# Issuing the twelve products of a chunk in another order

## The chip, the core and the metric

One core of one Trainium2 chip runs the whole program as one launch. The metric is the device time of that launch in microseconds. The time before is the median of three runs, 3394.32 us (3393.74 to 3398.85).

## The reference

The reference is one token stream of 256 tokens by 2048 features that passes through three blocks. What matters here is that nearly all of its work is fp32 matrix products with large weights: the input projections, the two branch outputs and the output projection of the first block; the input projection, the output projection, a gated feed-forward layer (2048 to 5632 and back) and a gated side input in the second; projections, an output projection and a convolved gated feed-forward layer (2048 to 5504 and back) in the third.

```
h = rms_norm(x, g_pre)
proj = h @ w_in
...
u_rwkv = (y_rwkv * jax.nn.silu(z_rwkv)) @ w_br_rwkv
merged = jax.nn.sigmoid(gate_mla) * u_mla + jax.nn.sigmoid(gate_rwkv) * u_rwkv
out = merged @ w_out
```

## The kernel before

**Three products for one.** Both operands of a large product are split into a high part, rounded to the type fp32r, and a low part, the rest. The product is then the sum of three: high weights by high data ("the rounded product", HH in the diff), high weights by low data (HL), low weights by high data (LH). All three add into the same range of PSUM. Each of the three is a weight load of 128 x 128 and a matmul that moves 256 columns (the tokens). Lines 462, 463 and 464 are HH, HL and LH; in the profile the weights' high part is `ring_hi` and the low part `ring_parts`, and the data's parts are `h_hi`/`h_lo`, `x_hi`/`x_lo`, `hid_hi`/`hid_lo` and so on.

**Chunks, halves, slots, groups.** A chunk is 128 rows of the weights by 512 columns, that is four tiles m of 128 x 128. It takes twelve products: three for each tile. Tiles 0 and 1 add into one PSUM bank, tiles 2 and 3 into the next. Two chunks are a half, two halves a slot of 1 MB, which SyncE loads from HBM into a ring of four. ScalarE (line 1158) rounds a half into a ring of high parts and VectorE (line 1837) subtracts it in place, which leaves the low part. Before each half TensorE waits for that subtraction (`lo_ready`), and with the half's last product it tells that the half's buffers are free (`half_used` or `w_used`). In the first group of a stage it also waits, before each chunk, for that chunk of the data's parts. A group is one set of 512 output columns: usually four slots, 64 tiles, 192 products.

**Where the form is used.** The function `by_parts` issues 6,736 tiles in this form (20,208 products): qa, kva, lora, rkv and z of the first block's input; br_rwkv and w_out; conv_in; w_out2; the feed-forward layers ffn2 and ffn3, each a loop of eleven rounds with two groups (j = 0 and 1) in a round; ple_gate, down2 and down3. The same form is written out apart from `by_parts` in kr (lines 534 to 536; a single output range), z2 (588 to 590), the gates (641 to 643), misc (959 to 968) and a part of v_q (480 to 482); the change leaves these alone. The other products are in plain fp32 (line 434, `by_feature`, and line 493).

The order of everything is written out by hand; nothing plans it.

Of the kernel before, what the change touches and what calls it, by code (L numbers as in the profile page):

```python
# [67 lines left out]
def slot0(stage, j=0):  # L68

    return FIRST[stage][0] + FIRST[stage][1] * j  # L70
# [123 lines left out]
PI_BELOW = 3.1415925  # L194
V_STEPS = 7
PAIR = {}
_n = [0, 0]
# [7 lines left out]
def build_program(nc, a):  # L205
# [200 lines left out]
    def _(pe):  # L406
# [30 lines left out]

        def by_parts(n, per, hi, lo, b, i=None, step=0, k0=0, last=None, ks=range(KPS), late=None, ready=None):
# [84 lines left out]
        h1_hi, h1_lo = (lambda k: H1_HI[:, k, :]), (lambda k: H1_LO[:, k, :])  # L523
        by_parts(slot0("qa"), 4, h1_hi, h1_lo, banks_free("qa", 0), ready=READY["h"])
        by_parts(slot0("kva"), 4, h1_hi, h1_lo, banks_free("kva", 0))
        b = banks_free("kr", 0)
        n = slot0("kr")
        e = SPLIT_AT[n]
        for half in range(2):
# [7 lines left out]
            ins.then_inc(S("half_used") if half == 0 else w_used, 1)  # L537
        by_parts(slot0("lora"), 4, h1_hi, h1_lo, banks_free("lora", 0))
        t.wait(S("squared"), 2)
# [13 lines left out]
        for j in range(6):  # L553
            by_parts(slot0("rkv", j), 4, h1_hi, h1_lo, banks_free("rkv", j))
        pe.wait_ge(S("rooted"), t.value(S("sum_ready")))
        kk_sums(0)
        by_parts(slot0("z", 0), 4, h1_hi, h1_lo, banks_free("z", 0))
        t.wait(S("kk_rooted"), 1)
        kk_sums(1)
        by_parts(slot0("z", 1), 4, h1_hi, h1_lo, banks_free("z", 1))  # L560

# [261 lines left out]
        for j in range(4):  # L823
            by_parts(slot0("br_rwkv", j), 2, lambda k: ZR_HI[:, k, :], lambda k: ZR_LO[:, k, :], banks_free("br_rwkv", j),
                     ready=READY["zr"] if j == 0 else None)
        for j in range(4):
            by_parts(slot0("w_out", j), 4, lambda k: M1_HI[:, k, :], lambda k: M1_LO[:, k, :], banks_free("w_out", j),
                     ready=READY["m1"] if j == 0 else None)
        sum_reduced(4, 0)
# [6 lines left out]
        for j in range(CONV_SPLIT):  # L836
            by_parts(slot0("conv_in", j), 4, lambda k: XC_HI[:, k, :], lambda k: XC_LO[:, k, :], banks_free("conv_in", j),
                     ready=READY["xc"] if j == 0 else None)
        for j in range(CONV_SPLIT, 4):
# [53 lines left out]
        mix_hi, mix_lo = (lambda k: MIX_HI[:, k, :]), (lambda k: MIX_LO[:, k, :])  # L893
        by_parts(slot0("w_out2"), 4, mix_hi, mix_lo, banks_free("w_out2", 0), ready=READY["mix"])
        pe.wait_ge(S("rooted"), t.value(S("sum_ready")))
        for j in range(1, 3):
            by_parts(slot0("w_out2", j), 4, mix_hi, mix_lo, banks_free("w_out2", j))

# [18 lines left out]
        b, n = banks_free("w_out2", 3), slot0("w_out2", 3)  # L917
        by_parts(n, 2, mix_hi, mix_lo, b, last=DC)
        shift_sum(SQ2)
        by_parts(n + 2, 2, mix_hi, mix_lo, b, k0=2 * KPS, last=DC)  # L920

        spread_sums(PRE, SQ2, 5)
        x_hi, x_lo = (lambda k: X_HI[:, k, :]), (lambda k: X_LO[:, k, :])
        with pe.Fori(0, 11) as i:
            for j in range(2):
                by_parts(slot0("ffn2", j), 4, x_hi, x_lo, banks_free("ffn2", j, i, 1), i, 8, ready=READY["x1"] if j == 0 else None)
        for j in range(4):
            n = slot0("down2", j)
            by_parts(n, 4, x_hi, x_lo, banks_free("ple_gate", j))
            pe.wait_ge(S("ple_read"), j + 1)  # L930
            by_parts(n + 4, 1, lambda k: P2_HI[:, k, :], lambda k: P2_LO[:, k, :], 4, ks=(0, 2))
            if j == 0:
                pe.wait_ge(S("hid_ready"), 11)
            hid_hi, hid_lo, b = lambda k: HID_HI[:, k, :], lambda k: HID_LO[:, k, :], banks_free("down2", j)
            if j < 3:
                by_parts(n + 5, 11, hid_hi, hid_lo, b, late=12 if j == 0 else None)
            else:
                by_parts(n + 5, 3, hid_hi, hid_lo, b, last=44)
                shift_sum(SQL)
                by_parts(n + 8, 8, hid_hi, hid_lo, b, k0=3 * KPS, last=44)  # L940
        spread_sums(X, SQL, 3)
# [172 lines left out]
        with pe.Fori(0, 11) as i:  # L1114
            for j in range(2):
                by_parts(slot0("ffn3", j), 4, lambda k: H3_HI[:, k, :], lambda k: H3_LO[:, k, :],
                         banks_free("ffn3", j, i, 1), i, 8, ready=READY["n2"] if j == 0 else None)
        pe.wait_ge(S("hid_ready"), 22)
        for j in range(4):
            by_parts(slot0("down3", j), 11, lambda k: HID3_HI[:, k, :], lambda k: HID3_LO[:, k, :],  # L1120
                     banks_free("down3", j), last=FF3 // P, late=23 if j == 0 else None)
        sum_reduced(4, 0)
# [1875 lines left out]
```

## Time and profile before

| what | value |
|---|---|
| runs | 3393.74, 3394.32, 3398.85 us; median 3394.32 us |
| profiled execution | span of 3388.4 us from its first to its last instruction; what lies outside the span is not in the trace |
| TensorE matmuls, busy | 3255.3 us, 96% of the span, 30,322 matmuls and as many weight loads |
| VectorE, ScalarE busy | 2275.4 us (67%), 1517.0 us (45%) |
| mean granted TensorE clock | 0.990 |

The busy time of TensorE counts overlapping matmuls once. A matmul's own duration in the trace (277 ns or so) is longer than the distance from one to the next, since each overlaps the next two; the distance between starts is what a product costs. The times in the timeline are given to 0.01 us.

### The profile page before, as it was taken

The page shows a single profiled execution, that of the slowest core. Times are in us where ns is not written, and L with a number is a line of the kernel's source. Part 1 is how long each engine was busy: PE and PEld are TensorE (multiplying, and loading weights), DVE is VectorE, ACT ScalarE, POOL GpSimd, SP SyncE. Part 2 cuts the span into 40 slices and gives each one's busy share as a digit, 9 for nine tenths or more (in the row PEclk, how much of TensorE's full clock was granted, in tenths as well). Part 3 has the DMA queues.
Part 4 walks back from the last instruction along what each step waited for, and adds up shares of the span by engine and source line. Part 5 has one row for each costly group of instructions (what it writes and reads, how often), then busy time and mean ns, then how long its engine had stood idle before and what let it go on. Part 6 is the DMA issues. An engine that isn't in the chain of part 4 may idle for free.

```text
span 3388.4 us, 71888 instructions
## 1 busy us (share of the span) xinstructions
PE 3255.3 (96%) x30322; PEld 3103.4 (92%) x30322; DVE 2275.4 (67%) x2978; ACT 1517.0 (45%) x1835; POOL 74.3 (2%) x154
## 2 busy tenths in 40 slices
PE   8999899999998999999999999999989999999998
PEld 8998888888898769999999999989879899999998
DVE  8776856565687977777655544565656777777545
ACT  5442454443244035544444343453454555545443
POOL 0000100000000000000000000000000000000000
PEclk9999999999999999999999999999999999999999
DMA  8758723232786544677655555534424455555554
GB/s 322 261 204 329 273 86 107 86 108 92 279 346 238 187 161 175 252 290 283 240 190 194 193 195 198 187 127 165 159 100 163 162 191 192 186 187 193 190 197 152
DMA packets 94146, 664.19 MB, mean 196 GB/s; under 512 B 10353, under 2 KB 10993, under 8 KB 15346
## 3 DMA queue, kind: packets, MB, share of 16 engines
q1 hardware_dynamic: 74736, 540.05, 44.4%
q0 software_dynamic: 14400, 104.86, 8.0%
q10 hardware_dynamic: 4802, 16.12, 1.2%
q8 instruction: 178, 2.92, 0.3%
q14 instruction: 30, 0.25, 0.0%
HBM read 654.70 MB, written 6.29 MB: 195 GB/s over the span
## 4 chain that ended last, share of the span: by engine, by line
PE 86%; DVE 9%; ACT 2%; issue 1%; DMA 1%; ACTq 0%; SPq 0%; DVEq 0%
PE ps L463 22%; PE ps L462 22%; PE ps L464 21%; PE ps L434 4%; PE ps L657 4%; PE ps L641 2%; PE ps L493 2%; PE ps L642 2%; PE ps L643 2%; DVE ring_parts L1837 2%; DVE work L1860 1%; DVE work L2113 1%; PE ps L506 1%; DVE ring_parts L1845 1%; PE ps L650 1%
## 5 line engine op out<-in xcount | busy, mean ns | idle before, releaser
L1837 DVE TENSOR_TENSOR ring_parts<-ring,ring_hi 128x1024 fp32r<-128x1024 f32 x866 | 1042.1, 1223 | 701.2 <-ACT ring_hi L1158 687.3
L1158 ACT ACTIVATE ring_hi<-ring 128x1024 fp32r<-128x1024 f32 x866 | 909.4, 1059 | 1141.6 <-PE ps L464 1094.9
L463 PE MATMUL ps<-h_lo,ring_hi 128*128 128x256 f32 x2624 | 729.2, 278 | 0.0
L462 PE MATMUL ps<-h_hi,ring_hi 128*128 128x256 f32 x2112 | 593.1, 281 | 15.8 <-DVE h_lo L1867 8.5
L464 PE MATMUL ps<-h_hi,ring_parts 128*128 128x256 f32 x2112 | 585.1, 277 | 0.0
L463 PEld LDWEIGHTS ps<-h_lo,ring_hi 128*128 128x128 f32 x2624 | 497.7, 190 | 1.4 <-issue 1.2
L462 PE MATMUL ps<-x_hi,ring_hi 128*128 128x256 f32 x1664 | 466.3, 280 | 9.7 <-DVE x_lo L1867 5.8
L463 PE MATMUL ps<-x_lo,ring_hi 128*128 128x256 f32 x1664 | 462.9, 278 | 0.0
L464 PE MATMUL ps<-x_hi,ring_parts 128*128 128x256 f32 x1664 | 461.0, 277 | 0.0
L462 PEld LDWEIGHTS ps<-h_hi,ring_hi 128*128 128x128 f32 x2112 | 397.0, 188 | 18.2 <-issue 9.8
L464 PEld LDWEIGHTS ps<-h_hi,ring_parts 128*128 128x128 f32 x2112 | 397.0, 188 | 0.0
L462 PE MATMUL ps<-hid_hi,ring_hi 128*128 128x256 f32 x1392 | 388.6, 279 | 0.0
L463 PE MATMUL ps<-hid_lo,ring_hi 128*128 128x256 f32 x1392 | 385.6, 277 | 0.0
L464 PE MATMUL ps<-hid_hi,ring_parts 128*128 128x256 f32 x1392 | 384.2, 276 | 0.0
L462 PEld LDWEIGHTS ps<-x_hi,ring_hi 128*128 128x128 f32 x1664 | 313.1, 188 | 10.2 <-issue 6.2
L463 PEld LDWEIGHTS ps<-x_lo,ring_hi 128*128 128x128 f32 x1664 | 316.4, 190 | 0.0
L464 PEld LDWEIGHTS ps<-x_hi,ring_parts 128*128 128x128 f32 x1664 | 313.1, 188 | 0.0
L463 PEld LDWEIGHTS ps<-hid_lo,ring_hi 128*128 128x128 f32 x1392 | 263.1, 189 | 0.0
L462 PEld LDWEIGHTS ps<-hid_hi,ring_hi 128*128 128x128 f32 x1392 | 260.3, 187 | 0.0
L464 PEld LDWEIGHTS ps<-hid_hi,ring_parts 128*128 128x128 f32 x1392 | 260.3, 187 | 0.0
L462 PE MATMUL ps<-hs_hi,ring_hi 128*128 128x256 f32 x768 | 216.6, 282 | 2.7 <-DVE ring_parts L1837 2.7
L464 PE MATMUL ps<-hs_hi,ring_parts 128*128 128x256 f32 x768 | 212.6, 277 | 0.0
(471 smaller groups left out, 5781.3 us busy)
## 6 DMA issues: line engine op xcount, KB each, us to landing
ring<-in_weights SPq DMA_DIRECT2D x511, 1024.0 KB, 4.8
work<-in_ada POOLq DMA_DIRECT2D x96, 1024.0 KB, 6.7
work<-in_c_row POOLq DMA_DIRECT2D x4, 1024.0 KB, 5.6
gate_store<-gate_out ACTq DMA_DIRECT2D x8, 512.0 KB, 6.2
work<-gate_store ACTq DMA_DIRECT2D x2, 2048.0 KB, 19.4
resid<-in_lora ACTq DMA_DIRECT2D x9, 256.0 KB, 5.4
resid<-in_x SPq DMA_DIRECT2D x4, 512.0 KB, 6.0
resid<-in_x ACTq DMA_DIRECT2D x1, 2048.0 KB, 28.0
```

The lines of the kernel that those rows point to most:

```text
L434: ins = mm(PS[:, b + m // 2, (m % 2) * T:(m % 2 + 1) * T], ws[:, k, m * P:(m + 1) * P], rhs(kc), start=(kc == 0 and m % 2 == 0), stop=(kc ...
L462: mm(o, w_hi[:, k, cols], hi(kc), start=(kc == 0 and m % 2 == 0), stop=False, skip_group_check=True)
L463: mm(o, w_hi[:, k, cols], lo(kc), start=False, stop=False, skip_group_check=True)
L464: ins = mm(o, w_lo[:, 2 * half + k, cols], hi(kc), start=False, stop=(kc == last - 1), skip_group_check=True)
L493: ins = mm(PS[:, b + m, :], lhs(kc, m), ws[:, k, :], start=(kc == 0 and not biased), stop=(kc == per * KPS - 1), skip_group_check=True)
L506: ins = mm(PS[:, bank, 0:T], ones, src[:, k, :], start=(begin and k == first), stop=(end and k == first + count - 1))
L641: mm(o, w_hi[:, k, cols], h1_hi(kc), start=(kc == 0 and m % 2 == 0), stop=False, skip_group_check=True)
L642: mm(o, w_hi[:, k, cols], h1_lo(kc), start=False, stop=False, skip_group_check=True)
L643: ins = mm(o, w_lo[:, 2 * half + k, cols], h1_hi(kc), start=False, stop=(kc == DC - 1), skip_group_check=True)
L657: return mm(out, lhs, rhs, start=start, stop=stop, skip_group_check=True)
L1158: A(high_ring(n)[:, 2 * (e % 2) + half, :], ring[:, n % RING, half * (SLOT // 2):(half + 1) * (SLOT // 2)], ACT.Copy)\
L1837: tt(lo, x, high_ring(n)[:, e % 4, :].bitcast(F32), ALU.subtract).then_inc(S("lo_ready"), 1)
```

## The change

In `by_parts` a list `order` of (tile, kind) pairs takes the place of the fixed sequence HH, HL, LH for tiles 0 to 3. Most calls get a list of their own. The twelve products of a chunk, their operands and their output ranges stay the same; only their sequence within the chunk differs. The flag that starts a PSUM bank moves to whichever product comes first in that bank, and the flag that ends a tile to that tile's last product.

```diff
+def tile_by_tile(*kinds):
+    return [(m, kind) for m in range(4) for kind in kinds]
+def there_and_back(*kinds):
+    return [(m, kind) for m in range(4) for kind in (kinds if m % 2 == 0 else kinds[::-1])]
+def kind_by_kind(tiles, *kinds):
+    return [(m, kind) for first in range(0, 4, tiles) for kind in kinds for m in range(first, first + tiles)]
+USUAL = tile_by_tile(HH, HL, LH)
+HIGH_LAST = tile_by_tile(HL, LH, HH)
+MIDDLE = tile_by_tile(HL, HH, LH)
+MIDDLE_BACK = tile_by_tile(LH, HH, HL)
+LOW_LAST = tile_by_tile(HH, LH, HL)
+LOW_FIRST = tile_by_tile(LH, HL, HH)
+SNAKE = there_and_back(HL, HH, LH)
+SNAKE_BACK = there_and_back(LH, HH, HL)
+PAIRED = kind_by_kind(2, HH, HL, LH)
+PAIRED_LOW_LAST = kind_by_kind(2, HH, LH, HL)
+ORDER = {
+    ("qa", 0): USUAL, ("kva", 0): SNAKE, ("lora", 0): PAIRED,
+    ("rkv", 0): USUAL, ("rkv", 1): LOW_LAST, ("rkv", 2): MIDDLE, ("rkv", 3): MIDDLE_BACK, ("rkv", 4): HIGH_LAST,
+    ("rkv", 5): LOW_FIRST, ("z", 0): SNAKE, ("z", 1): SNAKE_BACK,
+    ("br_rwkv", 0): USUAL, ("br_rwkv", 1): SNAKE, ("br_rwkv", 2): PAIRED, ("br_rwkv", 3): PAIRED_LOW_LAST,
+    ("w_out", 0): LOW_LAST, ("w_out", 1): MIDDLE, ("w_out", 2): SNAKE, ("w_out", 3): MIDDLE_BACK,
+    ("conv_in", 0): SNAKE, ("conv_in", 1): MIDDLE,
+    ("w_out2", 0): HIGH_LAST, ("w_out2", 1): LOW_FIRST, ("w_out2", 2): PAIRED, ("w_out2", 3): SNAKE,
+    ("ffn2", 0): USUAL, ("ffn2", 1): SNAKE,
+    ("ple_gate", 0): USUAL, ("ple_gate", 1): LOW_LAST, ("ple_gate", 2): MIDDLE, ("ple_gate", 3): PAIRED,
+    ("down2", 0): LOW_LAST, ("down2", 1): MIDDLE, ("down2", 2): MIDDLE_BACK, ("down2", 3): SNAKE_BACK,
+    ("ffn3", 0): MIDDLE, ("ffn3", 1): LOW_LAST,
+    ("down3", 0): PAIRED, ("down3", 1): PAIRED_LOW_LAST, ("down3", 2): HIGH_LAST, ("down3", 3): LOW_FIRST,
+}
...
-                        for m in range(4):
+                        begun, left = set(), [3] * 4
+                        for m, kind in order:
                             o = PS[:, b + m // 2, (m % 2) * T:(m % 2 + 1) * T]
                             cols = slice(m * P, (m + 1) * P)
-                            mm(o, w_hi[:, k, cols], hi(kc), start=(kc == 0 and m % 2 == 0), stop=False, skip_group_check=True)
-                            mm(o, w_hi[:, k, cols], lo(kc), start=False, stop=False, skip_group_check=True)
-                            ins = mm(o, w_lo[:, 2 * half + k, cols], hi(kc), start=False, stop=(kc == last - 1),
-                                     skip_group_check=True)
+                            left[m] -= 1
+                            ins = mm(o, w_lo[:, 2 * half + k, cols] if kind == LH else w_hi[:, k, cols],
+                                     lo(kc) if kind == HL else hi(kc), start=(kc == 0 and m // 2 not in begun),
+                                     stop=(kc == last - 1 and left[m] == 0), skip_group_check=True)
+                            begun.add(m // 2)
```

The groups of w_out3, q_ix, qk_sb and the side input of the second block are not in the table and keep the usual order.

## Rows read from the trace of the kernel before

**Rows 1.** The page: busy time, and the chain that ended last.

```profile
PE 3255.3 (96%) x30322; PEld 3103.4 (92%) x30322; DVE 2275.4 (67%) x2978; ACT 1517.0 (45%) x1835; POOL 74.3 (2%) x154
...
PE 86%; DVE 9%; ACT 2%; issue 1%; DMA 1%; ACTq 0%; SPq 0%; DVEq 0%
```

**Rows 2.** Windows over all engines: length, then each engine's busy time and count.

```profile
core 0: us, PE busy (x) PEld busy (x) DVE busy (x) ACT busy (x) POOL busy (x), PEclk, DMA share, GB/s
1050.00:1110.00 60.00, 49.99 (x380) 48.90 (x381) 45.99 (x68) 22.07 (x33) 2.12 (x4) 0.92 0.59 219
2660.00:3374.00 714.00, 714.00 (x6181) 714.00 (x6180) 470.56 (x580) 338.17 (x328) 0.00 (x0) 1.00 0.53 186
```

**Rows 3.** Waits of TensorE's matmuls: total us, times, longest.

```profile
PE ps L462 <- DVE ring_parts L1837: 20.4, 13, 3.8
```

**Rows 4.** Windows with line 463 (HL) alone, one for each tile.

```profile
core 0: us, PE busy (x) PEld busy (x), PEclk, DMA share, GB/s
1374.00:2148.00 774.00, 618.36 (x2232) 421.76 (x2232) 1.00 0.63 227
2660.00:3374.00 714.00, 570.51 (x2060) 389.25 (x2060) 1.00 0.53 186
2547.00:2634.00 87.00, 70.24 (x252) 47.10 (x251) 1.00 0.51 181
156.69:178.24 21.55, 17.02 (x62) 11.40 (x61) 1.00 0.89 338
1071.48:1083.14 11.66, 9.21 (x34) 6.17 (x33) 1.00 0.71 264
1091.06:1100.25 9.19, 7.26 (x27) 4.86 (x26) 1.00 0.77 294
2378.64:2383.23 4.59, 3.63 (x14) 2.43 (x13) 1.00 0.64 228
2394.41:2399.01 4.60, 3.64 (x14) 2.43 (x13) 1.00 0.47 196
```

**Rows 5.** Timeline of TensorE, kr's products (L534 to L536).

```profile
67.44 0.28 PE L534 MATMUL ps<-h_hi,ring_hi 128*128 128x256 f32 x1
...
72.64 0.28 PE L534 MATMUL ps<-h_hi,ring_hi 128*128 128x256 f32 x1
```

**Rows 6.** Timeline of TensorE, misc: first and last of seven equal places.

```profile
2237.66 0.28 PE L959 MATMUL ps<-hs_hi,ring_hi 128*128 128x256 f32 x1
...
2246.22 0.28 PE L959 MATMUL ps<-hs_hi,ring_hi 128*128 128x256 f32 x1
```

**Rows 7.** Timeline of TensorE while its granted clock was half.

```profile
1088.63 0.41 PE L462 MATMUL ps<-xc_hi,ring_hi 128*128 128x256 f32 x1
...
1089.91 0.41 PE L462 MATMUL ps<-xc_hi,ring_hi 128*128 128x256 f32 x1
```

**Rows 8.** Window over all engines inside that stretch.

```profile
1089.00:1090.50 1.50, 1.50 (x9) 1.50 (x8) 1.50 (x1) 0.00 (x0) 0.00 (x0) 0.50 0.00 0
```

**Rows 9.** Timeline of TensorE and its loads in the third feed-forward layer.

```profile
2999.85 0.28 PE L462 MATMUL ps<-h_hi,ring_hi 128*128 128x256 f32 x1
2999.85 0.19 PEld L463 LDWEIGHTS ps<-h_lo,ring_hi 128*128 128x128 f32 x1
2999.97 0.28 PE L463 MATMUL ps<-h_lo,ring_hi 128*128 128x256 f32 x1
2999.97 0.19 PEld L464 LDWEIGHTS ps<-h_hi,ring_parts 128*128 128x128 f32 x1
```

**Rows 10.** Groups of instructions by line: weight loads of the three kinds.

```profile
L463 PEld LDWEIGHTS ps<-x_lo,ring_hi 128*128 128x128 f32 x1664 | 316.4, 190 | 0.0
L464 PEld LDWEIGHTS ps<-x_hi,ring_parts 128*128 128x128 f32 x1664 | 313.1, 188 | 0.0
L462 PEld LDWEIGHTS ps<-x_hi,ring_hi 128*128 128x128 f32 x1664 | 313.1, 188 | 10.2 <-issue 6.2 <-DVE ring_parts L1837 4.0
```

More of the change, by code:

```diff
@@ L195 @@
 V_STEPS = 7
+HH, HL, LH = "high by high", "high by low", "low by high"
+def tile_by_tile(*kinds):
[28 more added lines that the diff above has]
+}
 PAIR = {}
@@ L436, in by_feature, with by_parts @@
                 ins.then_inc(w_used, 1)
-        def by_parts(n, per, hi, lo, b, i=None, step=0, k0=0, last=None, ks=range(KPS), late=None, ready=None):
+        def by_parts(n, per, hi, lo, b, i=None, step=0, k0=0, last=None, ks=range(KPS), late=None, ready=None, order=USUAL):
             last = k0 + per * len(ks) if last is None else last
@@ L523, in _ @@
         h1_hi, h1_lo = (lambda k: H1_HI[:, k, :]), (lambda k: H1_LO[:, k, :])
-        by_parts(slot0("qa"), 4, h1_hi, h1_lo, banks_free("qa", 0), ready=READY["h"])
-        by_parts(slot0("kva"), 4, h1_hi, h1_lo, banks_free("kva", 0))
+        by_parts(slot0("qa"), 4, h1_hi, h1_lo, banks_free("qa", 0), ready=READY["h"], order=ORDER["qa", 0])
+        by_parts(slot0("kva"), 4, h1_hi, h1_lo, banks_free("kva", 0), order=ORDER["kva", 0])
         b = banks_free("kr", 0)
@@ L537, in _ @@
             ins.then_inc(S("half_used") if half == 0 else w_used, 1)
-        by_parts(slot0("lora"), 4, h1_hi, h1_lo, banks_free("lora", 0))
+        by_parts(slot0("lora"), 4, h1_hi, h1_lo, banks_free("lora", 0), order=ORDER["lora", 0])
         t.wait(S("squared"), 2)
@@ L553, in _ @@
         for j in range(6):
-            by_parts(slot0("rkv", j), 4, h1_hi, h1_lo, banks_free("rkv", j))
+            by_parts(slot0("rkv", j), 4, h1_hi, h1_lo, banks_free("rkv", j), order=ORDER["rkv", j])
         pe.wait_ge(S("rooted"), t.value(S("sum_ready")))
         kk_sums(0)
-        by_parts(slot0("z", 0), 4, h1_hi, h1_lo, banks_free("z", 0))
+        by_parts(slot0("z", 0), 4, h1_hi, h1_lo, banks_free("z", 0), order=ORDER["z", 0])
         t.wait(S("kk_rooted"), 1)
         kk_sums(1)
-        by_parts(slot0("z", 1), 4, h1_hi, h1_lo, banks_free("z", 1))
+        by_parts(slot0("z", 1), 4, h1_hi, h1_lo, banks_free("z", 1), order=ORDER["z", 1])
         t.wait(S("latents_ready"), 2)
@@ L824, in _ @@
             by_parts(slot0("br_rwkv", j), 2, lambda k: ZR_HI[:, k, :], lambda k: ZR_LO[:, k, :], banks_free("br_rwkv", j),
-                     ready=READY["zr"] if j == 0 else None)
+                     ready=READY["zr"] if j == 0 else None, order=ORDER["br_rwkv", j])
         for j in range(4):
             by_parts(slot0("w_out", j), 4, lambda k: M1_HI[:, k, :], lambda k: M1_LO[:, k, :], banks_free("w_out", j),
-                     ready=READY["m1"] if j == 0 else None)
+                     ready=READY["m1"] if j == 0 else None, order=ORDER["w_out", j])
         sum_reduced(4, 0)
@@ L837, in _ @@
             by_parts(slot0("conv_in", j), 4, lambda k: XC_HI[:, k, :], lambda k: XC_LO[:, k, :], banks_free("conv_in", j),
-                     ready=READY["xc"] if j == 0 else None)
+                     ready=READY["xc"] if j == 0 else None, order=ORDER["conv_in", j])
         for j in range(CONV_SPLIT, 4):
@@ L893, in _ @@
         mix_hi, mix_lo = (lambda k: MIX_HI[:, k, :]), (lambda k: MIX_LO[:, k, :])
[L894 removed]
+        by_parts(slot0("w_out2"), 4, mix_hi, mix_lo, banks_free("w_out2", 0), ready=READY["mix"], order=ORDER["w_out2", 0])
         pe.wait_ge(S("rooted"), t.value(S("sum_ready")))
         for j in range(1, 3):
[L897 removed]
+            by_parts(slot0("w_out2", j), 4, mix_hi, mix_lo, banks_free("w_out2", j), order=ORDER["w_out2", j])
         def shift_sum(sq):
@@ L917, in _ @@
         b, n = banks_free("w_out2", 3), slot0("w_out2", 3)
-        by_parts(n, 2, mix_hi, mix_lo, b, last=DC)
+        by_parts(n, 2, mix_hi, mix_lo, b, last=DC, order=ORDER["w_out2", 3])
         shift_sum(SQ2)
-        by_parts(n + 2, 2, mix_hi, mix_lo, b, k0=2 * KPS, last=DC)
+        by_parts(n + 2, 2, mix_hi, mix_lo, b, k0=2 * KPS, last=DC, order=ORDER["w_out2", 3])
         spread_sums(PRE, SQ2, 5)
@@ L925, in _ @@
             for j in range(2):
-                by_parts(slot0("ffn2", j), 4, x_hi, x_lo, banks_free("ffn2", j, i, 1), i, 8, ready=READY["x1"] if j == 0 else None)
+                by_parts(slot0("ffn2", j), 4, x_hi, x_lo, banks_free("ffn2", j, i, 1), i, 8, ready=READY["x1"] if j == 0 else None,
+                         order=ORDER["ffn2", j])
         for j in range(4):
             n = slot0("down2", j)
-            by_parts(n, 4, x_hi, x_lo, banks_free("ple_gate", j))
+            by_parts(n, 4, x_hi, x_lo, banks_free("ple_gate", j), order=ORDER["ple_gate", j])
             pe.wait_ge(S("ple_read"), j + 1)
@@ L935, in _ @@
             if j < 3:
-                by_parts(n + 5, 11, hid_hi, hid_lo, b, late=12 if j == 0 else None)
+                by_parts(n + 5, 11, hid_hi, hid_lo, b, late=12 if j == 0 else None, order=ORDER["down2", j])
             else:
-                by_parts(n + 5, 3, hid_hi, hid_lo, b, last=44)
+                by_parts(n + 5, 3, hid_hi, hid_lo, b, last=44, order=ORDER["down2", j])
                 shift_sum(SQL)
-                by_parts(n + 8, 8, hid_hi, hid_lo, b, k0=3 * KPS, last=44)
+                by_parts(n + 8, 8, hid_hi, hid_lo, b, k0=3 * KPS, last=44, order=ORDER["down2", j])
         spread_sums(X, SQL, 3)
@@ L1116, in _ @@
                 by_parts(slot0("ffn3", j), 4, lambda k: H3_HI[:, k, :], lambda k: H3_LO[:, k, :],
-                         banks_free("ffn3", j, i, 1), i, 8, ready=READY["n2"] if j == 0 else None)
+                         banks_free("ffn3", j, i, 1), i, 8, ready=READY["n2"] if j == 0 else None,
+                         order=ORDER["ffn3", j])
         pe.wait_ge(S("hid_ready"), 22)
@@ L1120, in _ @@
             by_parts(slot0("down3", j), 11, lambda k: HID3_HI[:, k, :], lambda k: HID3_LO[:, k, :],
-                     banks_free("down3", j), last=FF3 // P, late=23 if j == 0 else None)
+                     banks_free("down3", j), last=FF3 // P, late=23 if j == 0 else None, order=ORDER["down3", j])
         sum_reduced(4, 0)
```

## The prediction

> **What bounds the kernel now.** I read the page first. TensorE is busy 96% of the span and carries 86% of the chain that ended last [rows 1], so a product that costs more or less to issue goes into the time almost undiminished. Then the windows. In the third feed-forward layer TensorE is busy for all of 714 us, while VectorE works 470.56 us and ScalarE 338.17 us of them [rows 2]: the splitting of the weights runs ahead with a third of its time to spare. The opposite stretch is conv_in, where TensorE is busy 49.99 us of 60 [rows 2] and waits for VectorE; in all, its first products of a half wait 20.4 us for the low parts, 13 times [rows 3]. So the places where VectorE sets the pace are few, and the 4,292 tiles of the two long stretches (2,232 and 2,060) are where the order can show.
>
> The third view is the distance from tile to tile. There is one HL product to a tile, so the count of its weight loads in an unbroken window is the number of tiles. The two long stretches give 774.00/2,232 = 346.8 and 714.00/2,060 = 346.6 ns for a tile, 115.6 ns for a product [rows 4]. The stretch of w_out3, whose low parts lie elsewhere in memory, gives 87.00/251 = 346.6 [rows 4]. But five shorter stretches with the very same order keep another pace from their first tile to their last: 21.55/61, 11.66/33, 9.19/26, 4.59/13 and 4.60/13, all within 353.1 to 353.8 ns [rows 4]. So there are two beats, 6.7 ns a tile apart, at the same granted clock of 1.00, and a stretch takes one of them and stays on it. I read that as two streams that lock to each other in one of two ways; which streams, no row says.
>
> **The change part by part.** *Instructions.* None is added or removed. A chunk keeps its twelve products, each with its own load: now there are 30,322 loads for 30,322 matmuls [rows 1], although HH and HL of a tile stand next to each other and load the same weights. So nothing is saved now by the repeated load, and an order that parts the two loses nothing. Cost: 0.
>
> *Waits.* TensorE waits for a half's low parts before the half's first product, and for a chunk of the data before the chunk's first product, whichever kind that is. The half's last product frees the buffers as before, after 24 products. ScalarE, VectorE and the ring's transfers on SyncE's queue are let go at the same points, so nothing is queued behind anything new. Cost: 0. If this cover were gone, the nearest row is the 20.4 us of waits [rows 3]; nothing in the change touches it.
>
> *Start and end flags.* They move to another of the same twelve products. Cost: 0; no row shows a product that starts a bank to be longer than one that doesn't.
>
> *The distance between products.* This is the only open term. I count tiles from the lists. Of 6,736 tiles 1,728 keep the usual order (w_out3 and the other hi/lo groups outside the table 768, the side input 32, qa 64, rkv 0 64, br_rwkv 0 32, ffn2 j = 0 704, ple_gate 0 64). The other 5,008 fall into four kinds:
> - 604 with HIGH_LAST or MIDDLE_BACK. Read round and round, HL, LH, HH is the usual cycle begun at another place: after each kind comes the same kind as before, only the tile changes at another point. kr already runs the usual three into one single output range for all its chunks: 15 steps in 5.20 us, 346.7 ns [rows 5]. So where the tile, that is the output range, changes within the cycle does not matter, and these cost 0.
> - 2,508 with LOW_LAST, MIDDLE or LOW_FIRST, 1,408 of them in ffn3. The cycle runs backwards: after HL comes HH, then LH.
> - 1,296 there and back, 704 of them in ffn2 j = 1: HL, HH, LH and back, so that two products with low data meet, and two with low weights.
> - 600 kind by kind over two tiles.
>
> For the last 4,404 tiles the trace has no row of the same order, so I bound them. The array's own share of a product comes from the stretch at the lower clock: granted clock 0.50 [rows 8], 1.2 GHz, six products in 1.28 us, 213.3 ns each [rows 7]; all three kinds have it, so at 2.4 GHz it is half, an estimate of 106.7 ns. A product costs 115.6, so 8.9 ns are not the array's. If an order freed all of it, 4,404 tiles would save 3 x 8.9 = 26.7 ns each, 118 us. From the other side, misc is the one place where the usual three alternate with three that swap the roles of data and weights: 72 products from 2237.66 to 2246.22, 118.9 ns each, 356.7 for three [rows 6]. That is 10.0 ns more than the fast beat; 4,404 tiles at that price are 44 us. Half of misc's products move a tile with a gap in it, so this is an outer bound. The nearer row is the slow beat, 6.7 ns a tile: 16.8 us for the 2,508, 8.7 us for the 1,296, 4.0 us for the 600, 29.5 us together.
>
> I take 0. What speaks for it: each load starts as the matmul before it starts, one per product (2999.85 and 2999.97) [rows 9], and the loads of the three kinds are alike within 2 ns, 188 to 190 [rows 10], so no kind is the dear one whose place could matter. All backward cycles keep one product with low data in three, as the usual one does. And the beat of 346.6 to 346.8 stood through every change of buffer, offset and output that the long stretches, w_out3 and kr bring [rows 4, 5].
>
> Two rules bear on the open term. The Trainium skill, page "TensorE: Matmul & The Clock Gate", section "Step-by-step: what each phase is for", says that the loads and the moving data have separate read ports, so that a load takes nothing from the running matmul; by it no order could cost anything, and the sum is 0 as well. Its section "Back-to-back issue gap" on the same page gives 256/2.4 + 2.5, an estimate of 109.2 ns for a product, 327.5 for a tile, whatever comes before it. The trace does not agree with it: a product of this form costs 115.6 ns, and the same order has two beats. By that rule an order that reached its floor would save 5,008 x 19.2 ns, some 96 us; by the rows I see nothing that would lead there.
>
> *The sum.* 0 on the profiled execution's span of 3388.4 us. The median of the runs lies 5.9 us above that span and the fastest run 5.3 us; the change doesn't touch what lies outside. So 3394 us.
>
> **The rivals.**
> - *Slower: the new orders take the slow beat.* For: the slow beat exists, is entered by the usual order after a mere wait, and lasts as long as the stretch; misc shows that a mixed order can be slower yet; here orders meet at each group's border, so the lock is tried anew some 80 times, and the long loops would keep a bad one for hundreds of tiles. Against: the long stretches never left the fast beat. Price 6.7 ns a tile: the backward cycles alone give 3394 + 16.8 = 3411 us, all 4,404 tiles 3424, at misc's price 3438. It decides from some 1,020 tiles on the slow beat (6.8 us), fewer than ffn3 alone has.
> - *Faster: fewer changes between high and low data.* There and back, and kind by kind, change the moved data twice in six products, the usual order four times. If all 26.7 ns belonged to the two changes of a tile, these 1,896 tiles would save 13.3 ns each, 25 us: 3369. If they come down by one step of 6.7 ns in each six products, 948 x 6.7 = 6.4 us: 3388. Against: misc, where data and weights change most, has no product near the array's 106.7, and at the lower clock all kinds are alike [rows 6, 7].
> - *VectorE's stretches hide it.* In conv_in and parts of the first block a slower product only shortens a wait [rows 2, 3]. That is at most the 20.4 us of waits and changes neither sign.
>
> **How the numbers follow.** No change of beat: 0.53. Slower by the slow beat, in part or all: 0.35; I give it this much because the row for it is at hand, only not which order enters it. Faster: 0.12. What this kernel's runs can tell from no change is 0.2%, 6.8 us, so the same three cases are the chances of same, slower and faster. The predicted time is that of the likeliest, 3394; by itself its range is 3388 to 3401. The range for 8 in 10 leaves about 0.07 below, where the faster case goes beyond a saving of 9 us, and about 0.1 above, past the case that all 4,404 tiles take the slow beat: 3385 to 3426.
>
> **What the profile after would show.** If I am right, windows over ffn2 with its mixed orders and over ffn3 with backward cycles again give 346.6 to 346.8 ns a tile, and matmuls and loads are again equal in number. The slower rival shows as 353 ns or more a tile in those windows, with the same counts, clock and waits; the faster one as less than 346 in every second group of ffn2 and in down3's first two groups. I would be wrong in the mechanism if TensorE's waits for low parts grew.

## The result, and the profile after

The changed kernel takes 3414.31 us (median of 3 runs, 3412.71 to 3414.95) where the kernel before takes 3394.32: ratio 1.0057, 95% interval 1.0037 to 1.0077. It is slower, by 20.0 us. The forecast was 3394 us, no change.

The page of the changed kernel gives busy times and the chain, and its view of waits those of TensorE's matmuls (total us, times, longest). All products of the table now stand on line 506; DVE's split is line 1883.

```profile
PE 3276.5 (96%) x30322; PEld 3124.5 (92%) x30322; DVE 2275.2 (67%) x2978; ACT 1517.2 (44%) x1835; POOL 74.3 (2%) x154
...
PE 86%; DVE 9%; ACT 2%; issue 1%; DMA 1%; ACTq 0%; SPq 0%; DVEq 0%
...
PE ps L506 <- DVE ring_parts L1883: 19.9, 11, 3.5
```

Counts and chain are those of [rows 1], VectorE and ScalarE are within 0.2 us of them, and the wait for low parts is 19.9 us for the 20.4 of [rows 3]. Only TensorE's own time grew, by 21.2 us, with as many products. So the products stand further apart. Windows of one group each, its first eight tiles left out, show where. They count the loads of low weights on line 506, one for each tile, so that length divided by count is the pace of a tile; in every window here the clock (the column behind the loads) is 1.00.

```profile
core 0: us, PEld busy (x), PEclk, DMA share, GB/s
1593.44:1612.85 19.41, 10.47 (x56) 1.00 0.82 312
1615.64:1635.24 19.60, 8.46 (x56) 1.00 0.79 314
2889.29:2908.71 19.42, 10.47 (x56) 1.00 0.57 211
2911.39:2931.18 19.79, 10.53 (x56) 1.00 0.58 206
3158.52:3215.92 57.40, 24.85 (x164) 1.00 0.55 192
3218.49:3275.89 57.40, 24.85 (x164) 1.00 0.53 189
3278.59:3335.45 56.86, 30.67 (x164) 1.00 0.53 191
3338.13:3396.08 57.95, 30.83 (x164) 1.00 0.41 146
2687.22:3396.08 708.86, 367.17 (x2024) 1.00 0.52 185
```

In order: ffn2 j = 0 (USUAL) 19.41/56 = 346.6 ns a tile, j = 1 (SNAKE) 350.0; ffn3 j = 0 (MIDDLE) 346.8, j = 1 (LOW_LAST) 353.4; down3 PAIRED 350.0, PAIRED_LOW_LAST 350.0, HIGH_LAST 346.7, LOW_FIRST 353.4. The last row is ffn3 from its second group and down3 together: 350.2 ns, where the kernel before had 346.6 [rows 4]. From here on I call the paces by their round numbers: the beats of 346.7 and 353.3 (those of [rows 4]) and, for orders that repeat only after six products, 350.0 or, as will be seen, 356.7.

Priced by group against 346.7, ffn2 j = 1 costs 704 x 3.3 = 2.3 us, ffn3 j = 1 704 x 6.7 = 4.7, down3 344 x 3.3 + 172 x 6.7 = 2.3. That is 9.3 us of the 20.0. The rest lies in the shorter groups ahead of ffn2 and between ffn2 and ffn3. The spans of the two profiled executions differ by 23.0 us. From load to load of `by_parts`, 8.7 us of that arise between the first one and the start of ffn2, 3.2 in ffn2, 4.4 between ffn2 and ffn3, 5.0 in ffn3 and 2.3 in down3. Two of the shorter groups, w_out2 j = 2 (PAIRED) and down2 j = 0 (LOW_LAST):

```profile
1304.52:1323.78 19.26, 8.29 (x54) 1.00 0.57 211
1887.24:1946.24 59.00, 31.40 (x167) 1.00 0.53 191
```

They have 356.7 and 353.3. So a six-product order can lose 10.0 ns a tile, the price that the prediction read from misc [rows 6].

### The profile page after: what moved, and what is told of

Its sections match the earlier page's. It is cut to its first block, busy times and chain, and to the rows that moved or that the text cites. A ratio compares the mean times of both kernels' runs of the same rounds, so it can differ in the third digit from the quotient of the medians.

```text
span 3411.4 us, 71888 instructions
## 1 busy us (share of the span) xinstructions
PE 3276.5 (96%) x30322; PEld 3124.5 (92%) x30322; DVE 2275.2 (67%) x2978; ACT 1517.2 (44%) x1835; POOL 74.3 (2%) x154
## 4 chain that ended last, share of the span: by engine, by line
PE 86%; DVE 9%; ACT 2%; issue 1%; DMA 1%; ACTq 0%; SPq 0%; DVEq 0%
PE ps L506 65%; PE ps L476 4%; PE ps L701 4%; PE ps L685 2%; PE ps L537 2%; PE ps L686 2%; PE ps L687 2%; DVE ring_parts L1883 2%; DVE work L1906 1%; DVE work L2159 1%; PE ps L550 1%; DVE ring_parts L1891 1%; DVE std L1867 1%; PE ps L694 0%; PE ps L764 0%
## 5 line engine op out<-in xcount | busy, mean ns | idle before, releaser
L506 PE MATMUL ps<-h_hi,ring_parts 128*128 128x256 f32 x2112 | 567.8, 279 | 1.1 <-DVE ring_parts L1883 1.1
L506 PE MATMUL ps<-x_lo,ring_hi 128*128 128x256 f32 x1664 | 404.0, 280 | 0.0
L506 PE MATMUL ps<-x_hi,ring_parts 128*128 128x256 f32 x1664 | 400.5, 278 | 0.0
L506 PE MATMUL ps<-hid_hi,ring_hi 128*128 128x256 f32 x1392 | 360.9, 279 | 0.0
L506 PE MATMUL ps<-hid_lo,ring_hi 128*128 128x256 f32 x1392 | 346.2, 279 | 0.0
L506 PE MATMUL ps<-hid_hi,ring_parts 128*128 128x256 f32 x1392 | 345.3, 278 | 0.0
L506 PEld LDWEIGHTS ps<-x_lo,ring_hi 128*128 128x128 f32 x1664 | 289.7, 190 | 0.0
L506 PEld LDWEIGHTS ps<-x_hi,ring_parts 128*128 128x128 f32 x1664 | 286.4, 189 | 0.0
L506 PEld LDWEIGHTS ps<-hid_lo,ring_hi 128*128 128x128 f32 x1392 | 243.0, 188 | 0.0
L506 PEld LDWEIGHTS ps<-hid_hi,ring_parts 128*128 128x128 f32 x1392 | 242.9, 188 | 0.0
```

Source lines behind the costliest of these rows:

```text
L506: ins = mm(o, w_lo[:, 2 * half + k, cols] if kind == LH else w_hi[:, k, cols], lo(kc) if kind == HL else hi(kc), start=(kc == 0 and m // 2 ...
```

## The experiments

Every kernel below starts from the changed one with USUAL in all groups, unless its edit says otherwise, and is compared with the kernel before on its own chip. Single runs have no interval, so the readings rest on the paces and not on the times. The rows are windows like those above, with the line that the products have in that kernel. In the expectations, a border is the place where a group in one order meets a group in another, and a stretch is thrown when it leaves one beat for another there.

**One order per stage.** Is a backward order slow by itself?

```
+    ("ffn2", 0): MIDDLE, ("ffn2", 1): MIDDLE,
+    ("ffn3", 0): LOW_LAST, ("ffn3", 1): LOW_LAST,
+    ("down3", 0): LOW_FIRST, ("down3", 1): LOW_FIRST, ("down3", 2): LOW_FIRST, ("down3", 3): LOW_FIRST,
+    ("w_out", 0): SNAKE, ("w_out", 1): SNAKE, ("w_out", 2): SNAKE, ("w_out", 3): SNAKE,
```

> One order per stage, so that no two orders meet inside a stage: ffn2 MIDDLE in both groups, ffn3 LOW_LAST in both, down3 LOW_FIRST in all four, w_out there-and-back (SNAKE) in all four, everything else usual. Theory of the border (a stretch holds one of two beats, and is thrown from one to the other where two orders meet): ffn2 and ffn3 each keep one beat, 346.7 or 353.3 ns a tile, through all eleven rounds with no alternation from group to group; since a stretch that starts after a wait mostly takes the fast beat, 346.7 is likelier in each. w_out 350.0 or 356.7 throughout. Rival (each order has its pace): ffn3 with LOW_LAST is at 353.3 in all 22 groups, as it was in the second group of every round after the change, ffn2 with MIDDLE at 346.7, down3 at 353.3.

Measured: 3407.09 us (before 3398.91). Second groups of ffn2 and ffn3, then a group of down3:

```profile
1618.65:1638.07 19.42, 10.47 (x56) 1.00 0.84 313
2906.18:2925.60 19.42, 10.47 (x56) 1.00 0.57 209
3210.92:3268.87 57.95, 30.83 (x164) 1.00 0.52 187
```

LOW_LAST, which had 353.4 in the changed kernel, runs at 346.8 in all groups of ffn3 but the first, which begins under waits, and MIDDLE likewise in ffn2. So neither order is slow. LOW_FIRST, which comes after a border from LOW_LAST, has 353.4 through all of down3.

**The two orders of ffn3 swapped.**

```
+    ("ffn2", 0): SNAKE, ("ffn2", 1): USUAL,
+    ("ffn3", 0): LOW_LAST, ("ffn3", 1): MIDDLE,
```

> The two groups of a round change places: ffn3 j = 0 LOW_LAST and j = 1 MIDDLE, ffn2 j = 0 SNAKE and j = 1 USUAL, all else usual. Theory of the border: the group that follows the border at which a high-data product is doubled or a low-data product skipped (MIDDLE before LOW_LAST) is on the other beat from the group after the opposite border, so ffn3 alternates between 346.7 and 353.3; which of the two goes with which order is set by where the stretch began, so it may be the reverse of the changed kernel. Rival (each order has its pace): LOW_LAST 353.3 and MIDDLE 346.7 in every round. Both: SNAKE 350.0, USUAL 346.7 in ffn2.

Measured: 3409.76 us (before 3398.91). ffn3 j = 0, j = 1 and a group of down3:

```profile
2884.14:2903.55 19.41, 10.47 (x56) 1.00 0.56 207
2906.47:2926.26 19.79, 10.53 (x56) 1.00 0.55 204
3213.86:3271.80 57.94, 30.83 (x164) 1.00 0.53 189
```

Now LOW_LAST has 346.6 and MIDDLE 353.4, the reverse of the changed kernel. So a pace belongs to no order: a border throws the stretch from one beat to the other, and the next border throws it back. down3, in the usual order, stays on the 353.3 that MIDDLE left behind: the border from MIDDLE to USUAL throws nothing.

**The usual cycle, begun elsewhere.** These orders have the usual sequence of kinds and change the tile at another point; the prediction took them at 0.

```
+    ("ffn2", 0): USUAL, ("ffn2", 1): HIGH_LAST,
+    ("ffn3", 0): USUAL, ("ffn3", 1): MIDDLE_BACK,
```

> Only the starting point of the usual cycle moves from group to group: ffn2 j = 0 USUAL and j = 1 HIGH_LAST (HL, LH, HH), ffn3 j = 0 USUAL and j = 1 MIDDLE_BACK (LH, HH, HL), all else usual. Inside a group every kind follows the same kind as before. Theory of the border: at each border a product of the cycle is skipped or doubled, so some groups run at 353.3 ns a tile, in a pattern that repeats each round or each second round. Rival (each order has its pace, and this cycle's is 346.7, as the prediction took it): 346.7 in all 44 groups, time as before.

Measured: 3403.71 us (before 3398.91). ffn2, USUAL and HIGH_LAST, then the first MIDDLE_BACK of ffn3:

```profile
1590.05:1609.46 19.41, 10.47 (x56) 1.00 0.85 313
1612.14:1631.93 19.79, 10.53 (x56) 1.00 0.79 309
2682.54:2701.61 19.07, 10.29 (x55) 1.00 0.56 207
```

They alternate as well, 346.6 and 353.4. So does ffn3 from its second round on; in the first, MIDDLE_BACK has 346.7 and so has the group behind it, so that one border left the beat as it was. So it isn't the backward cycle that throws.

**Four tiles kind by kind.** HH, HL and LH each for four tiles, so that the data change between high and low twice in twelve products.

```
+FOUR = kind_by_kind(4, HH, HL, LH)
...
+    ("ffn2", 0): FOUR, ("ffn2", 1): FOUR,
+    ("ffn3", 0): FOUR, ("ffn3", 1): FOUR,
+    ("down3", 0): FOUR, ("down3", 1): FOUR, ("down3", 2): FOUR, ("down3", 3): FOUR,
```

> Kind by kind over all four tiles (four HH, four HL, four LH) in ffn2, ffn3 and down3, all else usual: high and low data change places twice in twelve products, against eight times in the usual order and four in the pairs. Theory that the changes between high and low data cost time: below 346.7 ns a tile, by the pairs' step some 343. Theory of the beat (a repeating pattern of products locks to steps of 6.7 ns over its own length, and a longer pattern settles between): between 346.7 and 356.7, not below 346.7.

Measured: 3413.95 us (before 3398.91). A group of down3:

```profile
3218.73:3276.68 57.95, 21.94 (x164) 1.00 0.55 192
```

353.4, and the same in ffn2 and ffn3. The prediction's faster rival, that fewer changes of the data save time, falls.

**The low-weight product kept in its place.** By now I suspected its place among the tile's three products: last in USUAL and MIDDLE, in the middle in HIGH_LAST and LOW_LAST, first in MIDDLE_BACK and LOW_FIRST. Here each stage alternates between two orders of the same place, one forward and one backward.

```
+    ("ffn2", 0): HIGH_LAST, ("ffn2", 1): LOW_LAST,
+    ("ffn3", 0): USUAL, ("ffn3", 1): MIDDLE,
```

> Orders meet at every group border, but the low-weight product keeps its place of the three: ffn2 j = 0 HIGH_LAST (HL, LH, HH) and j = 1 LOW_LAST (HH, LH, HL), low weights in the middle of both; ffn3 j = 0 USUAL (HH, HL, LH) and j = 1 MIDDLE (HL, HH, LH), low weights last in both; all else usual. The cycle runs forwards in one group and backwards in the next. Theory of the weights: no alternation, each loop keeps one beat, 346.7 or 353.3 ns a tile, through all its groups. Rival of the border (any meeting of two orders throws the beat) and rival of the direction: alternation of 346.7 and 353.3 from group to group, some 4.7 us in each loop.

Measured: 3403.33 us (before 3398.65). Second groups of ffn2 and ffn3, then the group that follows ffn2, the first of ple_gate:

```profile
1612.74:1632.15 19.41, 10.47 (x56) 1.00 0.79 315
2907.16:2926.57 19.41, 10.47 (x56) 1.00 0.58 211
1858.35:1877.78 19.43, 10.34 (x55) 1.00 0.54 196
```

346.6 in all 42 groups behind the first of each stage: no border throws. But where ffn2 ends, LOW_LAST (low weights in the middle) meets the usual order (last), and from there the pace is 353.3, through ple_gate and down2 up to a wait in its last group. At these buffers a stretch changes its beat where the low-weight product changes its place.

The starts of single matmuls, in ns from the traces (the views round them to 10) and averaged over 500 tiles or more, show on which product the beat hangs. In the beat of 346.7 the product behind the low-weight one starts 112.5 ns after it, in the usual order, in MIDDLE and in LOW_LAST alike; the other two steps are 115.8 and 118.3. In the beat of 353.3 (down3 of the first two experiments) all three are 117.5 to 118.3. In ffn3 of the kernel before, each of the three steps stays within 1 ns over 1,200 tiles, while VectorE and ScalarE start and stop [rows 2], so the pace does not follow their work.

**The changed kernel once more,** without an edit.

> The changed kernel once more, as it is. Theory of the weights: in ffn2 and ffn3 the same alternation, 346.7 and 350.0, 346.7 and 353.3 (or 353.3 and 346.7) ns a tile; groups that begin after a wait may take the other beat than before, so that the time differs by a few us from one execution to the next. Rival (each order has its pace): the same pace group by group everywhere.

Measured: 3416.3 us (before 3398.65). Group by group the same paces, 346.6 and 350.0 in ffn2, 346.8 and 353.4 in ffn3; only groups that begin after a wait come out otherwise now and then.

**Parts left out.** This kernel takes the high part in place of the low one: of the data in ffn2, of the weights in ffn3, of both in down3.

```
+                            ins = mm(o, w_lo[:, 2 * half + k, cols] if kind == LH and low[0] else w_hi[:, k, cols],
+                                     lo(kc) if kind == HL and low[1] else hi(kc), start=(kc == 0 and m // 2 not in begun),
...
+                         order=ORDER["ffn2", j], low=(True, False))
...
+                         order=ORDER["ffn3", j], low=(False, True))
...
+                     banks_free("down3", j), last=FF3 // P, late=23 if j == 0 else None, order=ORDER["down3", j], low=(False, False))
```

> Usual order everywhere, but with parts of the work left out: in ffn2 the second product reads the high data in place of the low data (low data unused), in ffn3 the third product reads the high weights in place of the low weights (low weights unused), in down3 both, so that a tile's three products are the same product three times. Counts of loads and matmuls stay. So far a stretch is thrown to the other beat exactly where the distance from one low-weight product to the next changes, whatever the data do. Theory of the weights (the beat is tied to the low-weight product in every third load): ffn2 keeps 346.7 or 353.3 ns a tile; ffn3 and down3 have no such product, so both leave 346.7 and take a common pace of their own, 340 or 353 or 360. Rival of the data (the beat is tied to the low data in every third moving operand): the reverse, ffn2 and down3 leave 346.7 and ffn3 stays at 346.7 or 353.3.

Measured: 3414.28 us (before 3398.65). One group each of ffn2, ffn3 and down3, all loads of the line, three a tile (one more overlaps the window's start); the columns are PE, then PEld:

```profile
1616.41:1635.82 19.41, 19.41 (x170) 19.41 (x169) 1.00 0.79 311
2908.62:2928.41 19.79, 19.79 (x170) 19.79 (x169) 1.00 0.59 204
3218.14:3276.09 57.95, 57.95 (x494) 57.95 (x493) 1.00 0.54 187
```

High data alone leave ffn2 at 19.41/56 = 346.6, so the kind of data has no part in that beat. High weights alone have ffn3 and down3 at 353.4. By itself that could be chance, since the usual order can hold the same beat (w_out does in this kernel, with nothing left out, at 353.3); that the 346.7 needs two kinds of weights rests on the runs below that put both at one place. Nor is the place of the data ruled out: in w_out3 of the kernel before, whose low data lie elsewhere than those of the other stages, the short step (113.4 ns) stands ahead of the low-data product.

**Where the high weights lie.** The low weights lie 128 bytes past a multiple of 256, the high ones 192, the data 0 (but the low data of w_out3 128). If the two kinds of weights differ only by their address, moving a buffer must show it. The buffer of the high weights that serves all stages from br_rwkv on moves down, by 64 bytes first:

```
-    HI = own("ring_hi", 35504, 4, SLOT // 2)
+    HI = own("ring_hi", 35488, 4, SLOT // 2)
```

> Usual order everywhere and all products kept; only the buffer of high weights that serves all stages from br_rwkv on starts 64 bytes lower in SBUF, so that high and low weights begin at the same offset within 512 bytes (128), where they were at 192 and 128. Theory of the offset (the low-weight product differs because its weights lie at another offset): with equal offsets all three products are alike, so the pace leaves 346.7 ns a tile for the pace that three equal products have in the run with parts left out, and the time changes by up to 6.7 ns x 5,968 tiles, 40 us, either way. Rival (it is another property of the two buffers, or nothing to do with offsets): 346.7, time as before within 0.2%.

Measured: 3449.32 us (4 runs, 3448.1 to 3452.35), ratio 1.0144 with 1.0112 to 1.0176. Then, with 35456, 35472, 35392 and 35424 in that line:

> Usual order, all products kept; only the buffer of high weights (from br_rwkv on) starts at offset 0 within 512 bytes, where it was at 192; low weights stay at 128. With high weights at 192 a tile took 346.7 or 353.3 ns, with both at 128 it took 356.0. Theory that the offset within 128 bytes is what counts (0 and 128 alike, 64 and 192 alike): 356.0 ns a tile, time as in the run with both at 128 (some 50 us above before). Theory that the offset within 512 bytes counts: another pace than both. Rival that the offset counts only through its equality with the low weights': 346.7 or 353.3.

> As the run with high weights at 0, but with high weights at offset 64 within 512 bytes, low weights at 128. Theory of 128 bytes: as before, 346.7 or 353.3 ns a tile, time within 0.2% of before. Theory of 512 bytes: another pace. Rival of equality: 346.7 or 353.3.

> High weights at offset 256 within 512 bytes, low weights at 128. Theory of 128 bytes: 356.0 ns a tile. Theory of 512 bytes: another pace. Rival of equality: 346.7 or 353.3.

> High weights at offset 384 within 512 bytes, low weights at 128. Theory of 128 bytes: 356.0 ns a tile. Theory of 512 bytes: another pace. Rival of equality: 346.7 or 353.3.

Measured: 3454.23, 3438.54, 3454.27 and 3449.62 us (before 3400.0). The window from ffn3's second group to the end of down3, in the order of these five kernels:

```profile
2711.13:3431.67 720.54, 380.96 (x2024) 1.00 0.51 182
2714.55:3437.79 723.24, 382.69 (x2024) 1.00 0.51 182
2704.25:3422.09 717.84, 382.71 (x2024) 1.00 0.51 183
2714.61:3437.85 723.24, 382.68 (x2024) 1.00 0.51 182
2712.66:3433.20 720.54, 380.98 (x2024) 1.00 0.51 182
```

720.54/2024 = 356.0 ns a tile, 357.3, 354.7, 357.3, 356.0. High weights at 0 and at 256 bytes give the same, at 128 and 384 too, at 64 and 192 not. So neither forecast of the expectations holds (0 and 128 differ, 0 and 256 do not): the place within 256 bytes counts, and by up to 10.6 ns a tile. Two kinds of weights at the same 128 have 356.0, and not the 353.4 of high weights alone, so being alike is not all that counts.

**Where the low weights lie.** Which pair of places is it? An unused stretch ahead of the ring moves the ring (with constants and residual). The data of these products and the high weights move by 512 bytes, and so keep their place within 256. 16 words put the low weights at 192, like the high ones, 32 at 0, 48 at 64.

```
+    sb("pad0", [P, 16])
     ring_at = -(-nc.sbuf_base // 32) * 32
```

> All groups in the usual order; the ring with the low weights moved up by 64 bytes, so that both kinds of weights lie at 192 within 256 bytes. If the beat of 346.7 ns needs two kinds of weights at two offsets: every stage from br_rwkv on at 353.3 ns a tile, as the stage that read high weights alone, and some 3,424 to 3,430 us. If the offset of the high weights alone counts: 346.7 ns in most groups and 3,395 to 3,400 us, as before.

> The usual order; the low weights at 0 within 256 bytes, the high ones at 192 as before. If each weight's own offset sets its price: high weights at 0 took 357.3 ns a tile where those at 192 take 353.3, and one product in three reads low weights, so that some 1 to 2 ns are added, 348 to 355 ns a tile and 3,400 to 3,430 us. If the offset of the high weights alone counts: 346.7 and 3,395 to 3,400 us. If 346.7 is one lucky pair of offsets: 353 to 357 ns and 3,424 to 3,454 us.

> The usual order; the low weights at 64 within 256 bytes, the high ones at 192. If each weight's own offset sets its price: high weights at 64 were the cheapest of the moved ones (354.7 ns a tile against 356.0 at 128), so low weights at 64 are at least as cheap as those at 128: 345 to 347 ns a tile and 3,385 to 3,400 us, faster than both kernels at best. If 346.7 is one lucky pair of offsets: 353 to 357 ns and 3,424 to 3,454 us.

Measured: 3436.91, 3436.63 and 3438.37 us (before 3394.06). The long window of each; then w_out's second group in the first kernel and w_out2's in the third:

```profile
2705.37:3420.51 715.14, 380.51 (x2024) 1.00 0.51 184
2705.05:3420.19 715.14, 381.40 (x2024) 1.00 0.51 184
2700.03:3421.92 721.89, 379.50 (x2024) 1.00 0.51 182
...
982.15:1001.19 19.04, 10.51 (x56) 1.00 0.99 369
1276.69:1295.73 19.04, 10.51 (x56) 1.00 0.59 214
```

353.3, 353.3 and 356.7 in the long window, so moving either kind of weights loses the 346.7, at all places tried. The forecast that low weights at 64 would be cheap, each place having its own price, is wrong. The first time lies above what was expected, since the groups ahead of br_rwkv run at 353.3 too. But two of the kernels have a beat that I had not seen: 19.04/56 = 340.0.

**The new orders at the new places.** The changed kernel with its own table of orders, and the low weights at 192 (16 words) and at 64 (48 words).

> The changed kernel itself, with the low weights moved to 192 within 256 bytes, where the high ones lie. If what throws a stretch is the place of the product whose weights lie at another offset, no border can throw here: all groups of the two feed-forward stages and of down3 stay at one pace (353.3 ns a tile, or 340.0 after a lucky start), and the time is that of the run with one order at these offsets, some 3,437 us, within 0.2%. If it is the order of the products whatever the offsets: group by group two paces as in the changed kernel, ffn3 one group at one and the next at the other, and a time some 15 to 20 us from that.

> The changed kernel with the low weights at 64, the high ones at 192. If the place of the odd weights throws: with MIDDLE and LOW_LAST in turn ffn3 alternates between 356.7 and 340.0 ns a tile, the two paces of the run with one order at these offsets, and its mean comes to 348.4; that run's 3,438 us fall by the half of some 4,400 tiles that goes to 340.0, 16.7 ns each, about 20 to 37 us, to 3,400 to 3,418. If 340.0 was a matter of the start alone, which the order doesn't touch: 356.7 throughout and 3,435 to 3,442 us.

Measured: 3432.45 and 3372.54 us (before 3401.2). The first row is the long window of the first kernel; the others are, in the second, w_out2 j = 1 (LOW_FIRST) and 2 (PAIRED), ffn2 j = 1 (SNAKE), down2 j = 1 (MIDDLE), ffn3 j = 0 (MIDDLE) and 1 (LOW_LAST):

```profile
2700.77:3415.80 715.03, 367.47 (x2024) 1.00 0.52 184
...
1272.54:1292.52 19.98, 10.50 (x56) 1.00 0.57 207
1295.78:1314.82 19.04, 8.42 (x56) 1.00 0.59 216
1600.78:1619.82 19.04, 8.42 (x56) 1.00 0.83 319
1948.94:2006.06 57.12, 31.54 (x168) 1.00 0.57 204
2856.29:2875.67 19.38, 10.51 (x56) 1.00 0.60 213
2878.41:2898.38 19.97, 10.50 (x56) 1.00 0.55 205
```

With both kinds of weights at one place no border throws: 715.03/2024 = 353.3 from ffn3's second group to the end, and the same in ffn2, as the first of the two forecasts said. With the low weights at 64, ffn3 does swing in most rounds, between 346.1 (part of the group at 356.7, the rest at 340.0) and 356.6. What I had not expected is that most of the kernel settles at 340.0, so that the time lies below both forecasts. PAIRED takes w_out2 from 356.8 to 340.0 within its first chunk, and down2 then holds 340.0 through borders that threw it before.

**One six-product order everywhere.** The low weights at 64, SNAKE in every group, and as the default for the groups without an entry.

```
+    sb("pad0", [P, 48])
...
-        def by_parts(n, per, hi, lo, b, i=None, step=0, k0=0, last=None, ks=range(KPS), late=None, ready=None, order=USUAL):
+        def by_parts(n, per, hi, lo, b, i=None, step=0, k0=0, last=None, ks=range(KPS), late=None, ready=None, order=SNAKE):
```

> The low weights at 64, the high ones at 192, and the order SNAKE in every group, the groups without an order of their own too. If 340.0 ns is a pace that a six-product order falls into from any start and holds: 340.0 in all groups but just after waits, 6.7 ns under 346.7 for the tiles that had that before (some 6,300 of 6,736), so 42 us off the time before, less some 5 us of further waits for weights: 3,350 to 3,365 us, ratio 0.987 to 0.992. If the 340.0 of the run before came from its sequence of orders: some groups stay at 353 to 357, and the time is 3,372 to 3,430 us.

Measured: 3361.66 us (6 runs, 3357.58 to 3368.58) where the kernel before takes 3399.36: ratio 0.9883, 95% interval 0.9865 to 0.9901, a gain of 37.7 us, where the changed kernel lost 20.0. Windows from ffn2's fourth round into down2, of ffn3 and down3, and of w_out3, then the wait for low parts:

```profile
1503.71:2102.11 598.40, 264.97 (x1760) 1.00 0.60 223
2662.21:3352.19 689.98, 304.57 (x2024) 1.00 0.53 190
2537.79:2624.59 86.80, 37.78 (x248) 1.00 0.52 182
...
PE ps L510 <- DVE ring_parts L1887: 32.2, 14, 6.8
```

598.40/1760 = 340.0 over 598 us and every border in them; 340.9 in the long window, since some groups of ffn3 j = 0 begin off the beat; 350.0 in w_out3, perhaps because its low data lie elsewhere; no run moved them. The profiled execution is the longest of the six. Some 6.7 ns on some 6,300 tiles are 42 us, and 37.7 came: the wait for low parts is 11.8 us longer than in [rows 3] in this execution. SNAKE in all groups at the old places was not run; in w_out of the first experiment it had 350.0 there.

## Why the prediction was wrong

*Instructions, waits, flags: 0.* Right. Counts are as before, 30,322 loads and products, and the wait for low parts fell by 0.5 us.

*The distance between products: "I take 0".* This step failed. It was the one open term, and it was worth 20.0 us. Three of its supports fell with it:
- "No kind is the dear one whose place could matter": the loads are alike in duration, but the place of the low-weight product decides when a stretch is thrown. Where it stays, no border throws (42 groups at 346.6); where it moves, every second group of ffn3 runs at 353.4.
- HIGH_LAST and MIDDLE_BACK "cost 0" because the sequence of kinds is the usual one. They alternated 346.6 and 353.4 like the backward orders. kr [rows 5] has one order and no border, so it couldn't show this.
- The beat "stood through every change of buffer, offset and output". It stood through those that the kernel had. Moving the high weights by 64 bytes within 256 took it from 346.7 to 356.0.

*The bounds.* From below, 26.7 ns a tile was far too wide, and its sense was wrong at these places: no order here went under 346.6 (with the low weights at 64 one did, 340.0 against 356.7). From above, the 6.7 ns of [rows 4] is what a thrown group costs in an order of three products, and the 10.0 of misc, called an outer bound, is what six-product orders cost in some short groups (356.7). 3414.31 lies in the range of 3385 to 3426, but as the slower rival's case and not as the one that the prediction chose.

*The slower rival* was the right one, with its place (borders) and its price. What it lacked is the rule. Its price of "the backward cycles alone", 3411 us, was near the time by luck: the backward orders are not slow; one group of two in ffn3 stands on the other beat, and the six-product orders cost 3.3 ns in the long groups and 10.0 in some short ones. *The faster rival* fell, at these places, with the four-tile run (353.4). *VectorE's stretches* changed no sign.

*The two rules.* The page "TensorE: Matmul & The Clock Gate" of the Trainium skill, section "Step-by-step: what each phase is for", has loads and moving data on separate ports, and says that a load takes no read bandwidth from the running matmul. The prediction took from this that no order could cost anything. The runs do not agree: order moved the pace between 346.7 and 356.7, and the weights' place alone between 346.7 and 357.3; whether the ports have a part in it, they don't show. The same page of the Trainium skill, section "Back-to-back issue gap", leads to the estimate of 327.5 ns a tile, by a figure that it gives for a product by itself. The prediction's words "whatever comes before it" go further than the section, and the best pace in any run was 340.0.

**What is shown and what isn't.** Shown: the three-product orders themselves are not slow; borders that move the low-weight product throw the stretch at these places (between orders of three products, all in the loops of ffn2 and ffn3 but one), and borders that leave it do not; with both kinds of weights at 192 no border does; the weights' place within 256 bytes sets which paces exist. Not shown: which streams meet, and why. A price for each place is not enough, since one pair of places has two paces: high weights at 192 with low ones at 192, 128 and 64 have 340.0 or 353.3, 346.7 or 353.3, 340.0 or 356.7. That a six-product order falls into 340.0 at one place was only seen, not explained. PAIRED everywhere, SNAKE everywhere at the old places, and the data at other places were not tried.

## What to carry to other kernels

Where one engine issues back to back for most of the span, a reordering at equal counts can still cost half a per cent, and the place of its operands in memory more than one: read the pace of a tile as window length over load count, group by group, before believing a term of 0. When two paces of the same code show in a trace, ask what holds each of them, and try the buffers' places (64 bytes at a time) together with the order. The faster version here took both: the low weights at 64 alone gave 3438.37 us. A support that only says "this never changed here" doesn't cover an edit that changes something else.

## What the runs showed of the hardware

- Products of 256 columns at clock 1.00 keep sharp paces for hundreds of tiles: 340.0, 346.7, 350.0, 353.3, 354.7, 356.0, 356.7 and 357.3 ns for three were the commonest here.
- The weights' address within 256 bytes chooses among them: high weights at 192, 64, 128 and 0 with low ones at 128 give 346.7 or 353.3, then 354.7, 356.0 and 357.3.
- With the weights at 192 and 128, the beats of 346.7 and 353.3 differ above all in one step: the product behind the one with the low weights starts 112.5 ns after it, or 118.3.
- With the low weights at 64, the order SNAKE returns to 340.0 after waits and holds it, over 598 us in one stretch; the usual order at the same places has 356.7 in most groups.
